# The last layer's expert groups: row selection ahead of the combination, outputs gated as they leave PSUM, and the first pack combined before the last pack's matmuls

## The diff under test

Four things are changed, all in layer 1. The rows of group g+1 are selected before group g-1 is combined, and the gated selection of g+1 is turned after that. In groups 1 to 3 VectorE takes both halves of each pack's w2 output out of PSUM, multiplied by the second gate, in place of one plain copy on ScalarE and one on VectorE; the combined rows of these groups are then added to the stream in one instruction in place of two. In the last group pack 0 is combined before the last pack's w2 (by pairs), and pack 1 after it. The banks of the overflow branch are those of the last group's w2 jobs. The order of the jobs (and so of the banks) follows.

```diff
             for p in range(PACKS[layer] if layer == 0 else 2):
                 for half in range(2):
                     add("xt", layer, g, p, half)
-            if layer == 1:
+            if layer == 1 and g == 0:
                 add("gt", g)
...
+            if g + 1 < GROUPS:
+                rows_of(g + 1)
             if layer == 1 and g:
                 combined(g - 1)
-            if g + 1 < GROUPS:
-                rows_of(g + 1)
+            if layer == 1 and g + 1 < GROUPS:
+                add("gt", g + 1)
             for p in range(PACKS[layer]):
                 add("ht", layer, g, p)
             for p in range(PACKS[layer]):
+                if layer == 1 and g == GROUPS - 1 and p == 1:
+                    combined(g)
                 for half in range(2):
                     add("w2", layer, g, p, half)
-        if layer == 1:
-            combined(GROUPS - 1)
...
 # ScalarE
-                    for p in range(PACKS[layer]):
+                    for p in range(PACKS[layer] if layer == 0 or g == 0 else 0):
                         n = job("w2", layer, g, p, 0)
...
-                mean_squares([t], idle_hT, combined(4))
+                for half in range(2):
+                    taken(act, job("cb", GROUPS - 1, t, half))
+                mean_squares([t], idle_hT)
                 roots(t, t + 1)
...
 # TensorE
-                def combine_rows(g):
-
-                    for t in range(2):
-                        for half in range(2):
-                            begin(pe, job("cb", g, t, half))
-                    taken(pe, job("gt", g))
-                    for p in range(2):
+                def combine_rows(g, packs=range(2)):
+
+                    if packs[0] == 0:
+                        for t in range(2):
+                            for half in range(2):
+                                begin(pe, job("cb", g, t, half))
+                        taken(pe, job("gt", g))
+                    for p in packs:
                         for half in range(2):
                             taken(pe, job("w2", 1, g, p, half))
...
+                    if g + 1 < GROUPS:
+                        rows_turned(g + 1)
                     if layer == 1 and g:
                         combine_rows(g - 1)
-                    if g + 1 < GROUPS:
-                        rows_turned(g + 1)
+                    if layer == 1 and g + 1 < GROUPS:
+                        turn_gated(g + 1)
...
                         if per == 4 and g == GROUPS - 1 and p == PACKS[layer] - 1:
+                            combine_rows(g, [0])
                             second_by_pairs(g, p)
                             continue
...
                 overflow(layer)
                 if layer == 1:
-                    combine_rows(GROUPS - 1)
+                    combine_rows(GROUPS - 1, [1])
...
 # VectorE
+                if g:
+                    tt(res[:, t, cols], res[:, t, cols], bank(n)[:, :], ALU.add).then_inc(free_s[n % BANKS], 1)
+                    taken(dve, n)
+                    return
                 tmp = hT[:, half, :]
                 tt(tmp, bank(n)[:, :], bc_gate[:, 0, cols], ALU.mult).then_inc(free_s[n % BANKS], 1)
                 taken(dve, n)
...
                     for p in range(PACKS[layer]):
+                        if layer == 1 and g:
+                            for half in range(2):
+                                n = job("w2", 1, g, p, half)
+                                done(dve, n)
+                                tt(A(A_YS + p * D + half * D // 2, D // 2), bank(n)[:, :],
+                                   bc_gate[:, 0, D // 2 * half:D // 2 * half + D // 2], ALU.mult
+                                   ).then_inc(free_s[n % BANKS], 1)
+                            continue
                         n = job("w2", layer, g, p, 1)
```

More of the change, by code:

```diff
@@ L556, in ahead_unit, with late_bank @@
             return places[m - 12]
+        def late_bank(layer, i):
+            if layer == 0:
+                return banks[i]
+            return bank(job("w2", 1, GROUPS - 1, i // 2, i % 2))
         def gathered(j):
@@ L1296, in overflow @@
                         act.wait_ge(o("p1"), n + 1)
-                        act.activation(A(A_XGT, KC * S), banks[0][:, 0:KC * S], ACT.Copy).then_inc(o("a1"), 1)
+                        act.activation(A(A_XGT, KC * S), late_bank(layer, 0)[:, 0:KC * S], ACT.Copy).then_inc(o("a1"), 1)
                         act.wait_ge(o("p2"), n + 1)
-                        act.activation(A(A_SL[layer], 256)[0:S, :], banks[1][0:S, 0:HIDDEN], ACT.Silu
+                        act.activation(A(A_SL[layer], 256)[0:S, :], late_bank(layer, 1)[0:S, 0:HIDDEN], ACT.Silu
                                        ).then_inc(o("a2"), 1)
                         act.wait_ge(o("p3"), n + 1)
-                        act.activation(A(A_HIDT[layer], 2 * S), banks[2][:, 0:2 * S], ACT.Copy).then_inc(o("a3"), 1)
+                        act.activation(A(A_HIDT[layer], 2 * S), late_bank(layer, 2)[:, 0:2 * S], ACT.Copy).then_inc(o("a3"), 1)
                         act.wait_ge(o("y"), n + 2)
-                        act.activation(A((A_YS, A_LATE_YS)[layer], 512)[0:2 * S, :], banks[3][0:2 * S, :], ACT.Copy
+                        act.activation(A((A_YS, A_LATE_YS)[layer], 512)[0:2 * S, :], late_bank(layer, 3)[0:2 * S, :], ACT.Copy
                                        ).then_inc(o("a4"), 1)
@@ L1743, in overflow @@
                 with pe.If(count > S):
-                    for b in range(BANKS):
-                        taken(pe, end - BANKS + b)
+                    if layer == 0:
+                        for b in range(BANKS):
+                            taken(pe, end - BANKS + b)
+                    else:
+                        for i in range(4):
+                            taken(pe, job("w2", 1, GROUPS - 1, i // 2, i % 2))
                     pe.nop().then_inc(o("y"), 1)
@@ L1750, in overflow @@
                         for k in range(KC):
-                            ins = pe.transpose(banks[0][:, S * k:S * (k + 1)],
+                            ins = pe.transpose(late_bank(layer, 0)[:, S * k:S * (k + 1)],
                                                A(A_XG[layer], D)[0:S, k * P:(k + 1) * P], ident[0:S, 0:S])
@@ L1757, in overflow @@
                             for w in range(2):
-                                ins = pe.matmul(banks[1][S * w:S * (w + 1), 0:HIDDEN],
+                                ins = pe.matmul(late_bank(layer, 1)[S * w:S * (w + 1), 0:HIDDEN],
                                                 A(A_XGT + S * k, S), unit(w)[:, 256 * k:256 * (k + 1)],
@@ L1764, in overflow @@
                         for k in range(2):
-                            ins = pe.transpose(banks[2][:, S * k:S * (k + 1)],
+                            ins = pe.transpose(late_bank(layer, 2)[:, S * k:S * (k + 1)],
                                                A(A_HID[layer], 256)[0:S, k * P:(k + 1) * P], ident[0:S, 0:S])
@@ L1770, in overflow @@
                             for w in range(2):
-                                ins = pe.matmul(banks[3][S * w:S * (w + 1), :], A(A_HIDT[layer] + S * k, S),
+                                ins = pe.matmul(late_bank(layer, 3)[S * w:S * (w + 1), :], A(A_HIDT[layer] + S * k, S),
                                                 unit(2)[:, D * k + 512 * w:D * k + 512 * (w + 1)],
@@ L1795, in rows_selected, with turn_gated @@
                         ins.then_inc(full_s[n % BANKS], 1)
+                    if g == 0:
+                        turn_gated(0)
+                def turn_gated(g):
                     n = job("gt", g)
@@ L2346, in gated_selection, with add_combined @@
                 by_slot(g, lambda k: A(A_GATED_HOT + 2 * EXPERTS * k, 2, EXPERTS), A_GATED, s_gated)
-            def add_combined(g, t, half, s_done=None):
+            def add_combined(g, t, half):
                 n = job("cb", g, t, half)
@@ L2356, in add_combined @@
                 taken(dve, n)
[L2357 to L2361, removed]
+                step(tt(res[:, t, cols], res[:, t, cols], tmp, ALU.add))
             def route(layer):
@@ L2548, in overflow @@
                         dve.wait_ge(o("a2"), n + 1)
-                        tt(A(A_HID[layer], 256)[0:S, :], banks[1][S:2 * S, 0:HIDDEN], A(A_SL[layer], 256)[0:S, :], ALU.mult
+                        tt(A(A_HID[layer], 256)[0:S, :], late_bank(layer, 1)[S:2 * S, 0:HIDDEN], A(A_SL[layer], 256)[0:S, :], ALU.mult
                            ).then_inc(o("d2"), 1)
@@ L2727, in _ @@
             for half in range(2):
-                add_combined(GROUPS - 1, 0, half, s_comb if half else None)
+                add_combined(GROUPS - 1, 0, half)
             add_combined(GROUPS - 1, 1, 0)
             mean_with_eps(0, 1)
-            add_combined(GROUPS - 1, 1, 1, s_comb)
+            add_combined(GROUPS - 1, 1, 1)
             reciprocal_roots(0, 1, begun=True)
```

## The computation

```python
def hier_moe(h, gw, gb, ew, eb, w1, w3, w2):
    ...
    gates = (g_onehot[..., None] * w_in_group[..., None, :]).astype(h.dtype)
    out = jnp.zeros_like(h)
    for gi in range(N_GROUPS):
        hid = jax.nn.silu(h @ w1[gi]) * (h @ w3[gi])
        hid = hid.reshape(B, L, EXPERTS_PER_GROUP, EXPERT_HIDDEN) * gates[:, :, gi, :, None]
        out = out + hid.reshape(B, L, GROUP_HIDDEN) @ w2[gi]
    return out

# at the end of each layer, and after the last one
        x = x + g2 * hier_moe(modulate(rmsnorm(x, norm2_g[layer]), sh2, sc2), *moe_w)
    return rmsnorm(x, final_g)
```

## The kernel as it stood

| | |
|---|---|
| median of 3 runs | 1177.87 us (1174.97 to 1179.57) |
| profiled execution | 1174.29 us, span 1172.6 us |
| TensorE busy | 986.8 us (84%) |
| VectorE busy | 406.5 us (35%) |
| ScalarE busy | 291.7 us (25%) |
| DMA, all queues | 331.99 MB, mean 283 GB/s |
| chain that ended last | PE 62%, DMA 26%, DVE 6% |

### One profiled run, no edit

One profiled execution on the slowest core, in us unless ns is written; L12 is line 12 of the kernel. 1 busy time (PEld: TensorE's weight loads), 2 busy tenths in 40 slices (PEclk: granted clock), 3 DMA queues, 4 the chain that ended last, 5 costly groups with the idle time before them and its releaser, 6 DMA issues.

```text
span 1172.6 us, 15047 instructions
## 1 busy us (share of the span) xinstructions
PE 986.8 (84%) x6294; PEld 646.4 (55%) x6294; DVE 406.5 (35%) x741; ACT 291.7 (25%) x454; POOL 131.6 (11%) x154
## 2 busy tenths in 40 slices
PE   4799999889949987687727999999999788878775
PEld 2587776444447553344316878787877664423321
DVE  2743133652560210020158454333352542222023
ACT  4511222540110211020145355343442211000101
POOL 2401113210011202010011021110220000000000
PEclk9899999999969999999958999999999788887878
DMA  9946778994089999999963433334244979999993
GB/s 334 321 146 257 266 271 300 406 381 180 37 313 386 368 418 420 420 421 420 389 250 111 144 108 108 108 108 144 108 142 175 424 294 419 421 421 421 421 421 124
DMA packets 86972, 331.99 MB, mean 283 GB/s; under 512 B 9788, under 2 KB 34872, under 8 KB 61432
## 3 DMA queue, kind: packets, MB, share of 16 engines
q1 hardware_dynamic: 77448, 311.72, 68.0%
q0 software_dynamic: 9456, 19.29, 5.2%
HBM read 327.66 MB, written 11.70 MB: 289 GB/s over the span
## 4 chain that ended last, share of the span: by engine, by line
PE 62%; DMA 26%; DVE 6%; SPq 2%; issue 2%; ACT 1%; DVEq 0%; POOLq 0%; ACTq 0%
PE bank L1422 41%; DMA ring<-in_moe_w_dram 24%; PE bank L1870 5%; PE bank L1901 4%; PE bank L1451 3%; PE bank L1428 3%; PE bank L1793 3%; PE bank L1816 2%; DMA ring<-in_ada_w_dram 2%; SPq L655 1%; PE bank L1587 1%; SPq L701 1%; ACT hT L1195 0%; DMA arena<-y_d 0%; DVE arena L2569 0%
## 5 line engine op out<-in xcount | busy, mean ns | idle before, releaser
L1870 PE MATMUL bank<-ring,arena 128*64 128x256 f32 (+1 forms) x1920 | 193.3, 434 | 58.0 <-DMA ring<-in_moe_w_dram 56.4
L1870 PEld LDWEIGHTS bank<-ring,arena 128*64 128x64 f32 (+1 forms) x1920 | 102.0, 133 | 149.5 <-DMA ring<-in_moe_w_dram 98.7
L1422 PE MATMUL bank<-ring_parts,hT_parts 128*128 128x512 f32 x352 | 129.3, 397 | 2.5 <-DVE arena_parts L2657 2.5
L1422 PE MATMUL bank<-hT_parts,ring_parts 128*128 128x512 f32 (+1 forms) x288 | 105.8, 367 | 0.0
L2140 DVE TENSOR_TENSOR ring_parts<-ring,ring_parts 128x2048 fp32r<-128x2048 f32 x38 | 85.5, 2287 | 49.3 <-ACT ring_parts L1114 49.2
L1901 PE MATMUL bank<-ring,arena 128*64 128x512 f32 (+1 forms) x448 | 87.1, 618 | 17.4 <-DMA ring<-in_moe_w_dram 16.4
L1114 ACT ACTIVATE ring_parts<-ring 128x2048 fp32r<-128x2048 f32 x44 | 82.1, 1905 | 55.8 <-DMA ring<-in_w_in_e_dram 44.9
L1422 PE MATMUL bank<-ring_parts,arena_parts 128*128 128x512 f32 x288 | 94.7, 392 | 0.0
L2518 DVE TENSOR_TENSOR arena<-bank,arena 128x512 f32<-128x512 f32 x12 | 8.2, 690 | 241.6 <-PE bank L1870 202.6
L1422 PE MATMUL bank<-bc_gate_parts,ring_parts 128*128 128x512 f32 (+1 forms) x288 | 88.4, 375 | 3.2 <-DVE hT_parts L2164 2.5
L1422 PE MATMUL bank<-arena_parts,ring_parts 128*128 128x512 f32 (+1 forms) x288 | 85.8, 365 | 0.0
(11 more groups left out here) (244 smaller groups left out, 1122.4 us busy)
## 6 DMA issues: line engine op xcount, KB each, us to landing
ring<-in_moe_w_dram SPq DMA_DIRECT2D x180, 1024.0 KB, 25.8
ring<-in_ada_w_dram SPq DMA_DIRECT2D x48, 1024.0 KB, 16.1
ring<-in_w_in_o_dram SPq DMA_DIRECT2D x24, 1024.0 KB, 7.7
ring<-in_w_in_e_dram SPq DMA_DIRECT2D x12, 1024.0 KB, 15.4
ring<-in_w_out_o_dram SPq DMA_DIRECT2D x8, 1024.0 KB, 5.1
arena<-in_moe_w_dram SPq DMA_DIRECT2D x5, 1024.0 KB, 9.3
ring<-in_w_out_e_dram SPq DMA_DIRECT2D x4, 1024.0 KB, 20.0
hT<-in_moe_w_dram SPq DMA_DIRECT2D x4, 1024.0 KB, 9.4
```

What stands on the lines that cost most here:

```text
L1422: ins = pe.matmul(where, stationary, moving, start=(start and i == 0), stop=(last and i == len(pairs) - 1))
L1870: ins = pe.matmul(bank(n)[S * i:S * (i + 1), c:c + HIDDEN], A(A_XGT + p * D + k * P + S * i, S), moe_unit(layer, m0 + 2 * k + w)[:, HIDDEN ...
```

## Timing with the edit

The edit hardly moved the run time (-0.37%).

The changed kernel takes 1173.02 us (median of 22 runs, 1169.73 to 1177.87) against 1177.97 us of the kernel before in the same series. The ratio of the runs is 0.9963, 95% interval [0.9953, 0.9972], which is 4.4 us less [3.3, 5.5]; the two medians alone lie 4.95 us apart.

The account below looks back on a forecast made before the run. The weight stream was taken to bound the layer from 985 us, so only the tail behind the last weights counted: its last add 2.7 us earlier, nothing changed after, giving 1175.2 us, range 1171.5 to 1178.2.

Parts of the forecast that it names:

- Nothing from the groups ahead: Groups 1 and 2 of layer 1: reordered selection and combination and cheaper VectorE adds fall in TensorE's idle time, counted as nothing.
- The give-back of 1.9 us: Tail: of 3.6 us taken out, 1.9 us returns, as the last pack's second pair ends at 1156.4 instead of 1154.5.
- The exposed eviction and the shorter chain of adds: Tail: last eviction exposed (0.69), first add near 1158.3 instead of 1159.05; four 0.69 multiplications gone, last add 1161.4 instead of 1164.08.
- The way to a slower end: TensorE at half clock after the wait at 1144.75: both pairs 3.6 us further, end near 1179 us; slower by over 0.5%: 0.05.

## Looking back

### Why the prediction had the direction and the bounds right and a term of its sum wrong

The change makes the kernel 4.4 us faster (ratio 0.9963 [0.9953, 0.9972]), and the cause lies in the tail alone, the stretch around and behind the arrival of the last weights. Measured from GpSimd's load of the final gain, which one of the last weight units releases, the last add starts 11.44 us after that load in place of 15.49: 4.05 us less. Of these, 1.97 us are the four multiplications by the gate that left VectorE's chain (with the gating and the single add alone the last add came 13.52 after the mark), and the remaining 2.1 us are the half of the last combination that moved ahead of the last pack's matmuls (alone it gave 0.95 us in a trace with a lowered clock and 2.34 us at the full one). These shares are read from one trace each; the runs of either part alone, at ratios of 0.9989 [0.9974, 1.0005] and 0.9987 [0.9973, 1.0001], agree with them but are not clear of noise. The prediction was 1175.2 us, 2.7 us faster, within 0.5% and in a range from 1171.5 to 1178.2; the measured 1173.02 us lies in that range, but the gain is 1.6 times the forecast one.

**Nothing from the groups ahead: right.** The prediction gave no worth to the new order of selection and combination, nor to VectorE's lighter work in groups 1 and 2, since the weight stream bounds them. The order alone gave a ratio of 1.0014 [1.0000, 1.0028], and from group 0 to the mark all versions need 196.7 to 196.9 us.

**The give-back of 1.9 us: wrong, and this is the step that failed.** The prediction had the early combination give 3.6 us and take 1.9 us back, since it priced the last pack's two pairs of experts at 3.63 us each, one after the other; the trace before showed them so, with a wait for weights in between. Pushed behind the combination of the group's first pack (pack 0), the pairs met no wait and ran as one block of 5.38 us, not 7.26. The second pair's last unit of weights was only just in time: in the kernel before it landed 2.17 us after the load of the final gain, which in the changed kernel would be 1155.28 (an estimate), 1.2 us into the block and 0.5 us ahead of the loads below that start the second pair. The last pack's matmuls ended only 0.43 us later against the mark (6.36 in place of 5.93), and the first operation on the combined rows came 2.1 us earlier, not 0.75. The forecast put the last add 12.8 us after the load of the final gain; the block is 1.88 us shorter than priced, a later start of pack 0's second matmuls (7.17 ahead of that load in place of 7.48) takes 0.3 back and small differences 0.2, which leaves the 11.44 measured. With the combination put between the pairs each took 3.63 us again and the last add came 1.8 us later (13.27 after the mark), so it is their following each other that saves the time. How they do it can be read from the weight loads of the block, merged as in the timeline of the changed kernel (start, length, and behind the shapes the count):

```profile
1154.97 0.12 PEld L1865 LDWEIGHTS bank<-ring,arena 128*32 128x32 f32 x2 [0.31 <-issue]
1155.40 0.12 PEld L1865 LDWEIGHTS bank<-ring,arena 128*32 128x32 f32 x2 [0.31 <-issue]
1155.83 0.15 PEld L1865 LDWEIGHTS bank<-ring,arena 128*32 128x32 f32 x6 [0.31 <-issue]
1156.26 0.15 PEld L1865 LDWEIGHTS bank<-ring,arena 128*32 128x32 f32 x4 [0.28 <-issue]
1156.69 0.15 PEld L1865 LDWEIGHTS bank<-ring,arena 128*32 128x32 f32 x4 [0.28 <-issue]
1157.15 0.12 PEld L1865 LDWEIGHTS bank<-ring,arena 128*32 128x32 f32 x2 [0.31 <-issue]
```

At the two ends of the block two loads go in per 0.43 us, in the middle four and more. Each expert of a pack writes its own 32 partitions of PSUM. The first pair's second half and the second pair's first half belong to different experts, and by these counts they run side by side: three stretches of about 1.8 us in place of four, 5.4 us in all. The profile before had a row that warned of it: pack 0's second matmuls, with four experts issued in turn, took 3.64 us for the same 32 records. So the block lay between 3.64 and 7.26 us, and the order of issue, pair after pair, decides where. The Trainium skill, TensorEngine Tiling (Array Packing), section Key Properties, says that tiles operate independently and can load weights and multiply in parallel; the trace agrees, with 5.38 us for the block against 7.26 us for the two pairs apart.

**The exposed eviction and the shorter chain of adds: right.** From the end of the last pack's matmuls to the first add the prediction had 1.9 us (eviction, one matmul, handover), and the trace has 2.01. From the first add to the last it had 3.1 us, with the mean of tile 0 ahead of the last add in VectorE's order, and the trace has 3.07, where the kernel before needed 5.03 from its first multiplication to the last add.

**The way to a slower end: it was looked for at the wrong place.** The prediction feared half the clock behind pack 0's second matmuls, with 7.1 us for pack 0's half of the combination; that half took 3.67 us, and the granted clock was 1.00 over it and over the last pack's block. It fell earlier. In stage tables, first the kernel before, then the changed kernel, then the early combination alone, the granted clock (third value from the end) over the last unit of the first weights and over the combination of group 2, the group before the last, is:

```profile
1130.98:1131.98 1.00, 1.00 (x17) 0.42 (x17) 0.00 (x0) 0.00 (x0) 0.00 (x0) 1.00 1.00 418
1131.98:1139.10 7.12, 7.12 (x22) 3.30 (x19) 3.11 (x5) 0.00 (x0) 0.00 (x0) 1.00 1.01 421
```

```profile
1135.46:1137.27 1.81, 1.81 (x17) 0.59 (x17) 0.00 (x0) 0.00 (x0) 0.00 (x0) 0.53 1.01 421
1137.27:1145.24 7.97, 7.97 (x22) 3.66 (x19) 2.75 (x4) 0.00 (x0) 0.00 (x0) 0.89 1.02 425
```

```profile
1131.42:1133.28 1.86, 1.86 (x16) 0.59 (x16) 0.00 (x0) 0.11 (x1) 0.00 (x0) 0.50 1.02 423
1133.28:1142.20 8.92, 8.92 (x22) 3.99 (x19) 3.10 (x5) 0.00 (x0) 0.00 (x0) 0.79 1.02 423
```

TensorE waits for a unit of weights ahead of each short burst there, and the clock goes between 1.2 and 2.4 GHz; with 0.89 and 0.79 granted over the combination it took 0.8 and 1.8 us more than at 1.00. The tail of the kernel before can take such a delay up in its waits for weights: with the new order of selection and combination alone, which leaves that tail as it was, the combination took 7.85 us, the first pair of the last pack still waited 0.94 us for its weights, and the last add kept its 15.49 us. With pack 0's half of the combination moved ahead of the last pack the first pair has no wait left, and only the wait for the weights of pack 0's second matmuls can hide a delay (1.55 us of it stood in the trace at full clock). What exceeds it reaches the end: with the early combination alone it cost about 1.4 us of tail (14.54 against 13.15 with matmuls put into the waits, where the clock was 1.00). The last two units of first weights in the changed kernel show the fall:

```profile
1133.03 1.07 PE L1890 MATMUL bank<-ring,arena 128*32 128x256 f32 x16 [0.67 <-DMA ring<-in_moe_w_dram]
...
1135.46 1.88 PE L1890 MATMUL bank<-ring,arena 128*32 128x256 f32 x16 [1.36 <-DMA ring<-in_moe_w_dram]
```

The Trainium skill, TensorE: Matmul & The Clock Gate, section HAM oscillation — how this bites in real kernels, describes a kernel in which waits for DMA between bursts of matmuls, longer waits than these, throw the clock back so that the next burst starts at the lower level. The trace agrees in kind: a unit ran in 1.07 us at 1.00, a wait of 1.36 us followed, and the next unit took 1.88 us at 0.53.

What stays open: the two traces give 4.05 us and the runs 4.4 [3.3, 5.5]. The changed kernel's own trace has a lowered clock in it, of which about 0.3 us reached the tail (pack 0's second matmuls began 7.17 us ahead of the load of the final gain, and 7.50 ahead of it with the early combination alone at full clock), so a run at full clock should gain that much more, an estimate that no run here shows. How often the clock falls in unprofiled runs can't be seen.

### What to carry to other kernels

When work is pushed behind data that it used to wait for, price it as one block, not as the sum of the pieces that the waits had cut it into: here 5.38 us, not 7.26. A row of the same operations without a wait between them (here 3.64 us, issued in another order) gives a lower bound, and the order of issue says how near the block comes to it. And when a change takes a wait out of a tail, whatever had been hiding in that wait (here 1.4 us of delay by a lowered clock) comes onto the path.

### What the runs showed of the hardware

Matmuls for different 32-column parts of the array, issued one group behind the other, overlapped at the seam: 5.38 us for 32 records that took 3.63 us for each 16 when issued apart, and 3.64 us for all 32 when four experts alternate. The granted clock over the same burst of matmuls, the last unit of the last group's first weights, was 0.50, 0.53 or 1.00 from one trace to the next, and 1.00 over each of the last eight units with one more matmul in each wait.
